# The last 48 weight transfers as single chunks, each issued when the fourth ahead of it has landed

## What was changed

The last 48 chunks (of the 64 of `w_out`) become transfers of one chunk each; before, the last 8 were. The four transfers of two chunks stand ahead of them as before, so the first 8 chunks of `w_out` are still two transfers of four. Each of the 48 is issued only when the transfer four places ahead of it in the queue has landed in full, on all 16 DMA engines. The wait for the place stays. The order of chunks, the bytes and all arithmetic stay the same; places in the ring follow from the new sizes.

```diff
-FIRST_DEEP, LAST_PAIRS, LAST_ONES = START[B_US[1]], 8, 8
+FIRST_DEEP, LAST_PAIRS, LAST_ONES = START[B_US[1]], 8, 48
+IN_FLIGHT = 4
...
-assert all(FIRSTS[m - LANDED + 1] <= SENT_FREE[m] for m in range(LANDED, SENT))
+LOCKSTEP_FROM = SENT - LAST_ONES
+assert all(FIRSTS[m - LANDED + 1] <= SENT_FREE[m] for m in range(LANDED, LOCKSTEP_FROM + IN_FLIGHT))
...
             for m in range(SENT):
                 if SENT_FREE[m]:
                     sp.wait_ge(weights_free, SENT_FREE[m])
+                if m >= LOCKSTEP_FROM:
+                    sp.wait_ge(*landed(FIRSTS[m - IN_FLIGHT]))
                 if m == SENT - 1:
```

## The computation

```python
D_MODEL, SEQ = 4096, 256
h = rms_norm(x, norm_g)                       # 256 x 4096, float32
proj = h @ w_in                               # all inputs of both branches
pool_out = pool_mixer(pool_u, pool_w, pool_scale) * silu(pool_z)
nsa_out = nsa_sequence(q, kc, vc, ks, vs, kw, vw, gates) * silu(nsa_z)
gm = sigmoid(merge_g + merge_bias)
y = gm[:, :, 0] * (pool_out @ w_pool_up) + gm[:, :, 1] * (nsa_out @ w_nsa_up)
return x + (y @ w_out)                        # w_out: 4096 x 4096
```

## Where the time went without the edit

| | before |
|---|---|
| device time, median of 2 runs | 1296.19 us (1293.6 to 1298.79) |
| profiled execution, its own time | 1296.91 us |
| its span on the slowest core (core 7) | 1295.1 us |
| spans of the 8 cores | 1288.3 to 1295.1 us |
| TensorE busy | 1135.8 us (88%) |
| VectorE, ScalarE busy | 283.4 us (22%), 270.9 us (21%) |
| bytes moved by DMA, mean rate | 435.16 MB, 336 GB/s |
| chain that ended last | DMA 70%, PE 28% |

### Its profile

The page is one execution under the profiler, slowest core; times in us unless marked ns, Lnnn a source line. Parts: engine busy times, 40 slices in busy tenths (PEclk is TensorE's granted clock), DMA queues, the critical chain, the costliest instruction groups (busy, mean ns, idle before and its releaser), DMA issues.

```text
span 1295.1 us, 11029 instructions; the slowest of 8 cores (1288.3 to 1295.1 us)
## 1 busy us (share of the span) xinstructions
PE 1135.8 (88%) x4680; PEld 504.4 (39%) x4680; DVE 283.4 (22%) x442; ACT 270.9 (21%) x434; POOL 8.8 (1%) x14
## 2 busy tenths in 40 slices
PE   4899999999999999999999999998988777777667
PEld 1344444444446444444444444465333222222221
DVE  3121112111211232222222222386441000000000
ACT  3312112221221122212122222365532000000000
POOL 0000000000000000000000000000000000000000
PEclk9999999999999999999999999999999787788989
DMA  9999999999999999999999999999999999999996
GB/s 297 334 339 341 338 342 338 344 340 344 341 340 338 339 343 340 341 342 340 341 340 341 336 345 342 339 312 342 342 340 345 340 342 342 342 341 341 339 337 233
DMA packets 45793, 435.16 MB, mean 336 GB/s; under 512 B 5088, under 2 KB 5552, under 8 KB 8112
## 3 DMA queue, kind: packets, MB, share of 16 engines
q1 hardware_dynamic: 45744, 434.45, 98.7%
HBM read 433.91 MB, written 0.52 MB: 335 GB/s over the span
## 4 chain that ended last, share of the span: by engine, by line
DMA 70%; PE 28%; DVE 0%; ACT 0%; issue 0%; SPq 0%; DVEq 0%
DMA raw<-weights 47%; DMA raw_late<-weights 15%; PE ps L1073 15%; PE ps L1089 7%; DMA raw_late<-w_out 6%; PE ps L1041 2%; DMA raw<-w_out 2%; PE ps L1097 1%; PE ps L1026 1%; ACT w_hi L538 0%; PE ps L1230 0%; PE ps L1114 0%; DVE w_lo L721 0%; PE ps L1221 0%; DVE lo_late L721 0%
## 5 line engine op out<-in xcount | busy, mean ns | idle before, releaser
L1073 PE MATMUL ps<-raw,own 128*64 128x512 f32 x1736 | 433.0, 613 | 62.6 <-DMA raw<-weights 61.7
L721 DVE TENSOR_TENSOR w_lo<-raw,w_hi 128x512 fp32r<-128x512 f32 (+1 forms) x234 | 183.0, 787 | 627.1 <-ACT w_hi L538 626.8
L538 ACT ACTIVATE w_hi<-raw 128x512 fp32r<-128x512 f32 (+1 forms) x234 | 163.5, 706 | 637.2 <-DMA raw<-weights 631.2
L1089 PE MATMUL ps<-w_hi,act 128*128 128x512 f32 x768 | 262.1, 422 | 0.4 <-DVE w_lo L721 0.3
L1073 PEld LDWEIGHTS ps<-raw,own 128*64 128x64 f32 x1736 | 104.3, 137 | 250.0 <-issue 150.2
L1089 PEld LDWEIGHTS ps<-w_hi,act 128*128 128x128 f32 x768 | 135.0, 195 | 170.6 <-DVE w_lo L721 107.5
L1089 PE MATMUL ps<-w_lo,act 128*128 128x512 f32 x384 | 150.9, 393 | 0.0
L1041 PE MATMUL ps<-w_hi,act 128*80 128x512 f32 x256 | 73.8, 411 | 12.8 <-DVE w_lo L721 8.1
L1089 PEld LDWEIGHTS ps<-w_lo,act 128*128 128x128 f32 x384 | 74.6, 194 | 14.0
L1073 PE MATMUL ps<-raw,nsa 128*64 128x512 f32 x160 | 45.3, 719 | 17.2 <-DMA raw<-weights 17.2
L1041 PEld LDWEIGHTS ps<-w_hi,act 128*80 128x80 f32 x256 | 36.9, 154 | 51.0 <-DVE w_lo L721 15.8
(11 more groups left out here) (145 smaller groups left out, 446.1 us busy)
## 6 DMA issues: line engine op xcount, KB each, us to landing
raw<-weights SPq DMA_DIRECT2D x192, 1280.0 KB, 20.1
raw<-weights SPq DMA_DIRECT2D x30, 2048.0 KB, 26.6
raw_late<-weights SPq DMA_DIRECT2D x20, 2048.0 KB, 25.1
raw<-weights SPq DMA_DIRECT2D x16, 1072.0 KB, 24.2
raw<-weights SPq DMA_DIRECT2D x16, 1024.0 KB, 18.1
raw_late<-w_out SPq DMA_DIRECT2D x6, 2048.0 KB, 26.1
raw<-w_out SPq DMA_DIRECT2D x6, 2048.0 KB, 27.0
x<-x_t SPq DMA_DIRECT2D x8, 512.0 KB, 19.6
```

The source lines that it names most:

```text
L538: a.activation(w_hi[:, hi_place(c)], within(raw, raw_late, *split_columns(c)), ACT.Copy).then_inc(hi_done, 1)
L721: v.tensor_tensor(within(w_lo, lo_late, *columns), within(raw, raw_late, *columns), up(w_hi[:, hi_place(c)]), ALU.subtract).then_inc(split ...
L1073: m = mm(ps[bank_rows(n), bank, :], tokens, rows[:, n * BANK:(n + 1) * BANK], start=k.first, stop=k.last)
L1089: m = mm(ps[:, KVBANK + t, :], act[:, t, k.kv_kt, :, half], w, start=(k.kv_kt == 0 and i == 0), stop=(k.kv_kt == KT - 1 and i == 2))
```

## Forecast, written ahead of the run

The prediction took the weight stream to set the end, finished by one or two lagging DMA engines. A gain of 1 to 2 us against 1 to 2 us of lost overlap summed to about nothing: 1296 us, range 1289 to 1303.

## Timing with the edit

About level: a run takes 0.29% more time than it did.

| | before | after |
|---|---|---|
| device time, median | 1297.99 us (42 runs) | 1302.41 us (43 runs) |
| ratio to before | | 1.0029, 95% interval 1.0019 to 1.0040 |
| profiled execution, its own time | 1296.91 us | 1297.82 us |
| spans of the 8 cores | 1288.3 to 1295.1 us | 1289.6 to 1296.0 us |

The change made the kernel 0.29% slower, 3.8 us by the ratio. In some runs of either kernel the cores of one die have a lower granted clock and take longer; the medians hold these runs, the ratio and its interval do not. The first profiled execution of the changed kernel was close to its fastest (1297.80 us), so a second pair of traces follows under the experiments.

The account below looks back on a forecast made before the run.

Parts of the forecast that it names:

- What bounds the end: End of the w_out stream: one or two DMA engines 6 to 7 chunks behind finish alone; at most 6 us saved.
- Moved, not removed: Start of the hold: fast engines idle there instead; only the gap grown in the last 70 us gains, 1 to 2 us.
- the price of the held stretch: Held w_out transfers: lost overlap of 1 to 2 us, as about 1.9 us per landing is mostly hidden by queued chunks.
- The sum: End of the kernel: 1 to 2 us gained against 1 to 2 us of lost overlap, about nothing.
- The prediction's rule: Held stretch: three queued chunks (4.6 us) hide the 1.9 us round trip unless an engine is over 1.7 chunks ahead.
- The rival: Held 48 chunks: four in flight do not fill the queue, 10 us lost, 1306 us; no chance of its own given.

Follow-up runs that it names:

- second pair of traces: The changed kernel and the kernel before, both unedited, traced again on one chip; ratio to before 1.0041 (1.0024 to 1.0058).
- pairs: Changed kernel with its last 48 chunks as 20 held two-chunk transfers and 8 single; 1.0016 of before at eight chunks in flight, 1.0089 at four.

## Looking back

### Why the prediction was wrong

The prediction was 1296 us, no change, with a range of 1289 to 1303 us. Measured were 1302.41 us against 1297.99 us, slower by 0.29% (interval 0.19 to 0.40%). The direction was missed: what cutting and holding the transfers costs was priced too low. At four single transfers in flight the stream ran at 321 and 309 GB/s in the two traces, against 340 and 338 before, for some 60 us, and that took 3.3 and 5.1 us. This is the main cause of the measured loss.

**What bounds the end.** Said was: the weight stream sets the end, and in the last 10 us one or two DMA engines, six to seven chunks behind the others, end it alone. The traces agree. In the kernel before, the rate of the slowest core fell from 338 GB/s to 205 and then 60 GB/s in its last 10 us while chunks arrived 1.27 us apart. There the last of a chunk's 16 shares came about 12 us after the first and 1 to 2.5 us after the second last. With the hold in place those windows moved 319 and 283 GB/s on the slowest core.

**Moved, not removed.** Said was: holding the fast engines back makes the same loss appear where the hold begins, less 1 to 2 us, the part of the drift between the engines that grows in the last 70 us. In the main this held. In two traces of the changed kernel a dip of 2.9 and 3.3 us (in time at the full rate, mean over the cores) appeared at the start of the hold, and the tail was shorter by 4.0 and 2.7 us; the balance is a gain of 1.1 us in one and a loss of 0.6 us in the other. The gain is small, and the drift hardly grew: in the two traces of the kernel before, the last share of a transfer came 8.7 and 8.9 us after the first at 1150 to 1200 us, and 9.8 and 9.2 us at 1230 to 1280 us. With only the last 16 chunks single and held, so that dip and tail are exchanged but the hold is short, the kernel took 0.9996 of the time before, within its interval of no change.

**The step that failed: the price of the held stretch.** Said was 1 to 2 us of lost overlap, since three chunks (4.6 us) stay queued while a landing is seen and the next transfer starts (1.9 us), and nothing for the size of the transfers. The held stretch cost 3.3 and 5.1 us. Two things are in it.

*The hold.* Fewer chunks in flight lower the rate. With two chunks in flight it fell to 223 GB/s and the time rose by 2.7%. With pairs, whose size stays the same, the step from eight chunks in flight to four took the rate from 334 to 299 GB/s and the time from 1.0016 to 1.0089. With single transfers the step from eight to four is smaller, from 328 to 324 and 311 GB/s, and the times of the two (1.0012 and 1.0029 of before) can't be told apart.

*The size.* The sum had no term for cutting transfers of four chunks into single ones. With single transfers and no hold the rate was 327 GB/s against 338. If that carries over from its chip, about 2 us of the 3.3 and 5.1 us come with the single transfers, and the hold is left with about 1 and 3 us. But the time of that kernel was 1.0011 of before with an interval that holds 1, so the split is not settled. The Trainium skill, "DMA: Bandwidth & Descriptors", section "Bandwidth", asks for at least 1 MiB a transfer and gives 78% of the peak for 1 MB, measured on a single core with transfers issued from GpSimd. In the deep queue here, half a megabyte each gave 3% less rate than 2 MB each, in one trace.

Why the rate falls while the engines look busy is open. The prediction's rule was that the queue hides a round trip for an engine that is less than 1.7 chunks (2.7 us) ahead. In the changed kernel the drift, from the first to the last of a transfer's 16 shares, was only 1.6 and 1.8 us (medians), so by that rule the engines seldom ran dry, and their busy share stayed at 0.98 to 1.00 (means over the cores). Yet they moved fewer bytes in the same busy time. What they wait for inside a packet, no run shows.

**The rival.** The strongest way to be slower was said to be that four chunks do not fill the queue: a round of 7.0 us in place of 6.2, with 10 us lost. It named the right place at a third to half of its price: four chunks took 6.5 and 6.7 us by the rates of 324 and 311 GB/s, and 3.3 to 5.1 us were lost. With the engines' share at 0.98 to 1.00, though, the queue did not visibly run empty.

### What to carry to other kernels

A tail in which a few DMA engines finish alone is the sum of earlier unevenness: here a hold that evened the engines made the others idle for about as long when it began, so by itself it bought nothing. A hold also costs for as long as it lasts, so choose its depth by the round: with an estimated round trip of about 2 us besides the data, two transfers of half a megabyte in flight ran at 223 GB/s, four at 309 to 321, eight at 328, and the unheld large ones at 338. Before a change to the order or depth of a saturated stream, add up the bytes by window on both sides; if the total at the full rate does not shrink, neither does the time.

### What was not expected of the hardware

A DMA share near 1.00 did not mean full speed: at a share of 0.98 to 1.00 the rate was 338 to 340 GB/s with deep queues of large transfers and 309 to 321 GB/s with four single ones in flight. Only with two in flight did the share fall clearly (0.75 at 223 GB/s; with two pairs it was 0.96 at 299). The rate is to be read beside the share.

The 16 DMA engines of a core drift apart in a long stream. In the two traces of the kernel before, the last share of a transfer came 3.9 and 4.5 us after the first at 100 to 200 us of the span, 7.6 and 8.9 us at 400 to 500, 10.1 and 11.8 us at 700 to 800 (medians over the 8 cores), fell back to 7.7 and 7.0 us at 1000 to 1100, and was 9.8 and 9.2 us at 1230 to 1280. With each transfer held for the landing of the fourth ahead it was 1.6 and 1.8 us.

An issue on SP took longer in a deep queue of single transfers: on core 2 the median of those of w_out was 1.2 to 1.4 us and the longest 4.1 us without a hold, against a median of 0.33 us and at most 0.7 us with four in flight. Issues of SP on core 2 for the single transfers without a hold, and after them the store of the first half of the output (start, us, line, what, count; a row merges several):

```profile
1261.64 16.26 SPq L490 DMA_DIRECT2D raw_late<-w_out  x10
1277.94 10.61 SPq L490 DMA_DIRECT2D raw<-w_out  x7
1288.60 1.27 SPq L486 DMA_DIRECT2D raw<-w_out  x1
1289.91 1.44 SPq L487 DMA_DIRECT2D raw<-w_out  x1
1291.39 1.18 SPq L501 DMA_DIRECT2D out_y<-out_t  x1
```

The same three last issues in the kernel after, with four in flight:

```profile
1286.09 0.33 SPq L488 DMA_DIRECT2D raw<-w_out  x1
1286.46 0.42 SPq L489 DMA_DIRECT2D raw<-w_out  x1
1286.94 0.42 SPq L503 DMA_DIRECT2D out_y<-out_t  x1
```

With all 8 cores streaming, a core got about 338 GB/s. In the tail, where few engines of a core still ran, the last one took 32 KB in 1.27 us, which for 16 would be 413 GB/s, an estimate. Both are in line with the Trainium skill, "HBM Reference", section "Specifications (TRN2)", which gives about 358 GB/s as a core's share when both cores of a memory domain stream and about 425 GB/s for a core alone; no run here had a core alone.
